# TensorE's counts and ordinals in an expert loop: one load of twelve side by side per round in place of ten single loads

## The chip, the cores and the metric

The program runs on one core of one Trainium2 chip. The metric is its device time in microseconds (us), median of the runs of one kernel; below is better.

## The reference, cut to what matters

The reference is a decoder block over 512 tokens of width 1024: attention and pooling, then a mixture of 32 experts of which every token takes four. The experts' part is what the change touches:

```python
logits = (hf @ router_w + router_b).astype(jnp.float32)
top_vals, top_idx = lax.top_k(logits, TOP_K)
...
counts = jax.ops.segment_sum(jnp.ones((A,), jnp.int32), e_flat, num_segments=N_EXPERTS)
...
    gu = xs @ w_gu[e] + b_gu[e]
    gate = jnp.minimum(gu[:, :D_FF], SWIGLU_LIMIT)
    up = jnp.clip(gu[:, D_FF:], -SWIGLU_LIMIT, SWIGLU_LIMIT)
    glu = gate * jax.nn.sigmoid(SWIGLU_ALPHA * gate)
    y = ((up + 1.0) * glu) @ w_down[e] + b_down[e]
```

Each expert has 8 MB of gate and up weights and 4 MB of down weights in float32, and sees only the tokens routed to it, whose number is known when the router has run.

## The kernel before

**Stages.** Up to about 265 us the kernel does the attention and pooling, the router, and the counting. Then a loop of 16 rounds takes two experts a round (s = 0 and s = 1), on every engine at once; experts are numbered 0 to 31 and rounds 0 to 15 below. After it the rows of all experts are gathered, summed and normed.

**Weights.** SyncE (SP) issues all weight transfers in one queue, 1 MB each: expert `e` uses `gu_slot_b` when it is even and `gu_slot_a` when it is odd, and both use the one `dn_slot`. Before a chunk's transfer SP waits until PE has used what stood there (semaphores `gu_part`, `gu_done`, `y_half`, `y_done`; lines 453 and 456), and until the third last transfer has landed (`AHEAD = 3`). Line 431 is the transfer of a gate and up chunk, 436 that of a down chunk; at most three are under way.

**Work by count.** PE tells three cases apart by an expert's count of tokens: over 32, a part with 64 columns (`pair_up`, line 1653, and `pair_down`, line 1685); a remainder of up to 32 tokens (`rest > 0`), a part with 32 columns (`rest_up`, line 1663, and `rest_down`, line 1698); over 96, a second wide part. Each stands in a `pe.If`. Semaphores count blocks over all experts, so PE also needs the ordinal of the expert's first block (`q`), of the next expert's first block (`q_next`) and the ordinal of its first result (`u`).

**Where the numbers come from.** VectorE (DVE) computes them into `counts_i`, one row of int32 on partition 0, with a region for each kind: the counts at 0, `Q_AT`, `U_AT`, `A_AT`, `Z_AT`, and `C_AT` for `rest`. The last write, line 1233, releases `ordinals_ready`, on which SP (line 494), PE, ScalarE (ACT) and GpSimd (POOL) wait. `take_x(1)` (line 1145, DVE) follows it and releases `xe_ready`, the wait of PE's first expert.

**PE's loop.** `value_load` (line 1718) reads one number into a register. `loads_of` calls it five times. It is called at the top of a round for expert s = 0, and in the middle of expert 0, behind its gate and up part and ahead of `turn_act(0)` (line 1671) and `turn_x` (line 1639), for expert s = 1. In the middle of expert s = 1 there are no loads.

The other engines read `counts_i` for themselves, and go on doing so in both kernels.

Of the kernel before, what the change touches and what calls it, by code (L numbers as in the profile page):

```python
# [9 lines left out]
I32 = mybir.dt.int32  # L10
U32 = mybir.dt.uint32
ALU = mybir.AluOpType
# [4 lines left out]
S = 512  # L17
# [10 lines left out]
NE = 32  # L28
# [6 lines left out]
NB = 4  # L35
# [23 lines left out]
Q_AT = NE + 2  # L59
U_AT = Q_AT + NE + 1  # L60
A_AT = U_AT + NE + 1
Z_AT = A_AT + NE + 1
C_AT = Z_AT + NE + 1
X_AT = C_AT + NE


class Count:
# [18 lines left out]
def hybrid_block(nc, x, positions, attn_norm_w, w_in, lambda_q1, lambda_k1, lambda_q2, lambda_k2,  # L86
# [3 lines left out]
    with ctx:  # L90
# [15 lines left out]
        iota_n = sb("iota_n", [P, BLK])  # L106
# [17 lines left out]
        def part(flat, at, *dims):  # L124
            n = int(np.prod(dims))
            v = flat[:, at:at + n]
            if len(dims) == 1:
                return v
            names = "abcd"[:len(dims)]
            return v.rearrange("p (%s) -> p %s" % (" ".join(names), " ".join(names)),  # L130
                               **dict(zip(names, dims)))
# [14 lines left out]
        sh = shared[:, :]  # L146
# [24 lines left out]
        count_f = part(sh, 8024, NE)  # L171
# [49 lines left out]
        row_id = sm[:, 161:162]  # L221
        edge = sm[:, 164:180]
        extra_e = counts_i[0:1, X_AT + 1:X_AT + 1 + MAX_EXTRA]
        ss_2 = sm[:, 130:134]
        rstd_2 = sm[:, 134:138]
        extra_base = sm[:, 138:138 + MAX_EXTRA]
# [689 lines left out]
        def _(dve):  # L916
# [255 lines left out]
            hot(0)  # L1172
            select_bias(0, 0)
            seq.tick(V.memset(counts_i[0:1, NE:NE + 2], 0))
            dve.wait_ge(first_sum, 1)
            seq.tick(V.tensor_copy(parts[:, 0, 0:2], ps[:, 6, 0:2]))
            seq.settle()
# [37 lines left out]
            seq.tick(V.reduce_sum(q_total[0:1, :], last, AX))  # L1215
            seq.settle()
            seq.tick(V.tensor_tensor(counts_i[0:1, C_AT:C_AT + NE], c_f[0:1, :], more[0:1, 2, :], ALU.subtract))
            seq.tick(V.tensor_scalar(counts_i[0:1, Q_AT + NE:Q_AT + NE + 1], q_total[0:1, :], float(NE), None, ALU.add))
            seq.tick(V.tensor_scalar(counts_i[0:1, U_AT + NE:U_AT + NE + 1], last[:, 1:2], float(NE), None, ALU.add))
            seq.tick(V.tensor_copy(counts_i[0:1, A_AT + NE:A_AT + NE + 1], last[:, 0:1]))  # L1220
# [7 lines left out]
            seq.tick(V.tensor_copy(counts_i[0:1, A_AT:A_AT + NE], more_sum[0:1, 0, :]))  # L1228
            seq.settle()
            seq.tick(V.tensor_copy(counts_i[0:1, U_AT:U_AT + NE], u_f[0:1, :]))  # L1230
            seq.tick(V.tensor_tensor(counts_i[0:1, Z_AT:Z_AT + NE], u_f[0:1, :], more_sum[0:1, 0, :], ALU.subtract))
            seq.settle()
            V.tensor_tensor(counts_i[0:1, Q_AT:Q_AT + NE], q_f[0:1, :], iota_n[0:1, 0:NE],
# [167 lines left out]
        def _(pe):  # L1401
# [312 lines left out]
            turn_x(0, 1, 1)  # L1714
            pe.wait_ge(ordinals_ready, 1)

            def pe_load(at, most):
                return pe.value_load(counts_i[0:1, bass.ds(at, 1)], min_val=0, max_val=most)

            def loads_of(e):  # L1720
                return (pe_load(e, S), pe_load(e + C_AT, 1), pe_load(e + Q_AT, NB * NE),
                        pe_load(e + (Q_AT + 1), NB * NE), pe_load(e + U_AT, 2 * NE))

            def expert(it, s, now):
                slot, e = 1 - s, it * 2 + s
                count, rest, q, q_next, u = now
                n_dn = it * 32 + (16 * s + 16)
                pe.wait_ge(xe_ready, it * 2 + (s + 1))
                for g in range(4):
                    for j in (2 * g, 2 * g + 1):  # L1730
                        pe.wait_ge(gu_loaded[slot][j], it * 16 + 16)
                    with pe.If(count > HB):
                        pair_up(slot, s, 0, g)
                    with pe.If(rest > 0):
                        rest_up(slot, s, g)
                    with pe.If(count > 3 * HB):
                        pair_up(slot, s, PAIR, g)
                    if g == 0:
                        sum_indices(it * 2 + (s + 2), it * 2 + (s + 3))
                    if g == 1:  # L1740
                        spread_parts(1 - s, it * 2 + (s + 3))
                after = loads_of(it * 2 + 1) if s == 0 else None
                with pe.If(count > HB):
                    turn_act(0, q + 1)
                turn_x(1 - s, it * 2 + (s + 2), it + (s + 1))
                pe.wait_ge(yr_ready, u + 1)
                for c in range(2):
                    pe.wait_ge(dn_loaded[c], n_dn)
                with pe.If(count > HB):
                    pair_down(s, 0, (0, 1), q + 1)  # L1750
                    turn_act(1, q + 2)
                    pair_down(s, 0, (2, 3), q + 1)
                with pe.If(count > 3 * HB):
                    turn_act(2, q + 3)
                    turn_act(3, q + 4)
                with pe.If(rest > 0):
                    turn_act(2, q_next)
                for c in range(2, 4):
                    pe.wait_ge(dn_loaded[c], n_dn)
                with pe.If(count > HB):  # L1760
                    pair_down(s, 0, (4, 5, 6, 7), q + 2)
                with pe.If(count > 3 * HB):
                    pair_down(s, 1, range(FT), q + 4)
                with pe.If(rest > 0):
                    rest_down(s, q_next)
                return after

            with pe.Fori(0, NE // 2) as it:
                after = expert(it, 0, loads_of(it * 2))
                expert(it, 1, after)  # L1770
            pe.wait_ge(extra_ready, 1)
            q_all = pe.value_load(counts_i[0:1, Q_AT + NE:Q_AT + NE + 1], min_val=0, max_val=NB * NE)
# [47 lines left out]
```

## Time and profile before

| what | value |
|---|---|
| device time, median of 3 runs | 1363.82 us (1363.39 to 1363.85) |
| profiled execution, its own time | 1358.46 us |
| profiled execution, span from first to last instruction | 1356.7 us |
| mean granted TensorE clock over the span | 0.941 |
| PE busy (matmul) | 1184.4 us, 87% of the span |
| DVE, ACT, POOL busy | 362.1, 245.1, 162.7 us |
| HBM read and written | 445.68 MB, 26.87 MB: 348 GB/s over the span |

The page names an engine's busy time and, in its part 4, the chain of work that ended last, followed back from the end: a step is either the work of an engine, a transfer, or "issue", time in which the engine waited for nothing that the profile shows. Instructions of an engine's own queue (register operations, loads of a register, branches, waits) are not counted as busy, but the trace lists them by line with "q" behind the engine's name; PE's stand under PEldq. The profiled execution is 5.4 us (0.4%) shorter than the median of the runs.

### The profile page before, as it was taken

How to read it: one execution, taken by the hardware profiler on the slowest of the kernel's cores; microseconds unless marked ns; L12 is line 12 of the kernel's file. 1: busy time of each engine (PE TensorE's matmuls, PEld its weight loads, DVE VectorE, ACT ScalarE, POOL GpSimd, SP SyncE). 2: the span in 40 equal slices, each digit the busy share in tenths (PEclk: the TensorE clock that was granted, in tenths of full speed). 3: DMA queues.
4: the chain of work that ended last, by engine and by line, in shares of the span. 5: the costliest groups of instructions: out<-in, count | busy, mean ns of one | idle time of the engine just before them, and what ended most of it. 6: DMA issues, size and time to landing. Idle time of an engine off the chain costs nothing.

```text
span 1356.7 us, 21883 instructions
## 1 busy us (share of the span) xinstructions
PE 1184.4 (87%) x6498; PEld 443.8 (33%) x6499; DVE 362.1 (27%) x933; ACT 245.1 (18%) x412; POOL 162.7 (12%) x215
## 2 busy tenths in 40 slices
PE   7999999299889989989988889998888999989971
PEld 3444554123322323323332223333222333333320
DVE  3115622621312112212212112123112132212255
ACT  2114510111111112112122012121111121121112
POOL 2543210100000100100010000000000000000002
PEclk9999999599989989989999889999898999999985
DMA  9910093448699999999989999999999999999983
GB/s 325 381 77 8 36 421 141 172 190 331 256 407 409 412 408 403 406 419 418 390 344 409 412 413 413 394 413 404 397 418 402 411 407 406 411 408 411 391 332 133
DMA packets 93991, 466.00 MB, mean 343 GB/s; under 512 B 11083, under 2 KB 11136, under 8 KB 61098
## 3 DMA queue, kind: packets, MB, share of 16 engines
q1 hardware_dynamic: 84080, 443.05, 81.3%
q0 software_dynamic: 7200, 17.06, 3.5%
q10 hardware_dynamic: 2682, 5.54, 1.2%
q8 instruction: 15, 0.25, 0.1%
q14 instruction: 14, 0.11, 0.0%
HBM read 445.68 MB, written 26.87 MB: 348 GB/s over the span
## 4 chain that ended last, share of the span: by engine, by line
DMA 46%; PE 43%; DVE 5%; issue 3%; ACT 2%; SPq 0%; POOL 0%; ACTq 0%; POOLq 0%; DVEq 0%
DMA gu_slot_b<-in_w_gate_up 16%; DMA gu_slot_a<-in_w_gate_up 15%; PE ps L1653 15%; DMA dn_slot<-in_w_down 12%; PE ps L1685 8%; PE ps L1435 4%; PE ps L1520 4%; PE ps L1663 2%; PE ps L1449 2%; PE ps L1698 1%; PE ps L1512 1%; PE ps L1671 1%; DMA ys_dram<-shared,small 1%; DVE gu_slot_b L1279 1%; ACT gu_slot_a L807 1%
## 5 line engine op out<-in xcount | busy, mean ns | idle before, releaser
L1653 PE MATMUL ps<-gu_slot_a,shared 128*64 128x512 f32 x1152 | 261.4, 596 | 0.0
L1685 PE MATMUL ps<-dn_slot,shared 128*64 128x512 f32 x1024 | 253.6, 637 | 0.5 <-issue 0.3
L1653 PE MATMUL ps<-gu_slot_b,shared 128*64 128x512 f32 x896 | 209.3, 608 | 0.0
L677 POOL DMA_INDIRECT ys_dram<-shared,small x45 | 46.3, 1028 | 819.8 <-ACT shared L863 819.8
L1653 PEld LDWEIGHTS ps<-gu_slot_a,shared 128*64 128x64 f32 x1152 | 79.0, 137 | 139.5 <-issue 136.1
L856 ACT ACTIVATE shared<-shared 128x256 f32<-128x256 f32 x77 | 32.1, 417 | 462.8 <-DVE shared L1151 462.8
L1685 PEld LDWEIGHTS ps<-dn_slot,shared 128*64 128x64 f32 x1024 | 74.0, 145 | 125.5 <-issue 122.8
L1133 DVE CAST small<-ps 128x3 bf16<-128x3 f32 x34 | 5.6, 164 | 379.8 <-PE ps L1625 379.6
L1653 PEld LDWEIGHTS ps<-gu_slot_b,shared 128*64 128x64 f32 x896 | 63.3, 139 | 108.8 <-issue 106.6
L856 ACT ACT_TABLE_LOAD x45 | 57.7, 1283 | 117.9 <-issue 117.7
L1151 DVE TENSOR_SCALAR shared<-ps 128x256 f32<-128x256 f32 x77 | 32.4, 421 | 160.4 <-PE ps L1653 156.6
L863 ACT ACTIVATE shared<-ps 128x512 f32<-128x512 f32 (+1 forms) x45 | 24.1, 535 | 264.5 <-PE ps L1685 264.3
L863 ACT ACT_TABLE_LOAD x45 | 57.7, 1283 | 59.9 <-PE ps L1698 57.4
L1167 DVE COPY shared<-ps 128x256 f32<-128x256 f32 x77 | 32.4, 421 | 118.2 <-PE ps L1671 118.1
L1663 PE MATMUL ps<-gu_slot_b,shared 128*32 128x512 f32 x512 | 63.2, 617 | 0.0
L1671 PE MATMUL ps<-ident,shared 128*128 128x128 f32 x154 | 35.7, 316 | 26.4 <-DVE shared L1162 14.7
L1435 PE MATMUL ps<-gu_slot_b,gu_slot_a 128*128 128x512 f32 x128 | 58.4, 611 | 0.1
L1520 PE MATMUL ps<-dn_slot,shared 128*128 128x512 f32 x128 | 57.5, 596 | 0.0
L658 POOL DMA_INDIRECT shared<-xn_dram,small x34 | 34.2, 1005 | 172.7 <-issue 131.2
L1698 PE MATMUL ps<-dn_slot,shared 128*32 128x256 f32 x832 | 49.2, 391 | 0.0
L1680 PE MATMUL ps<-bias_parts,shared 96*64 96x512 bf16 x64 | 15.5, 480 | 38.1 <-DMA dn_slot<-in_w_down 38.1
L1671 PEld LDWEIGHTS ps<-ident,shared 128*128 128x128 f32 x154 | 16.2, 147 | 94.3 <-issue 63.3
(250 smaller groups left out, 960.6 us busy)
## 6 DMA issues: line engine op xcount, KB each, us to landing
gu_slot_b<-in_w_gate_up SPq DMA_DIRECT2D x128, 1024.0 KB, 7.4
gu_slot_a<-in_w_gate_up SPq DMA_DIRECT2D x128, 1024.0 KB, 7.4
dn_slot<-in_w_down SPq DMA_DIRECT2D x128, 1024.0 KB, 7.9
ys_dram<-gu_slot_a SPq DMA_DIRECT2D x1, 10240.0 KB, 53.1
gu_slot_b<-in_w_in SPq DMA_DIRECT2D x4, 2048.0 KB, 17.6
gu_slot_b<-ys_dram SPq DMA_DIRECT2D x6, 1024.0 KB, 13.4
dn_slot<-in_w_out SPq DMA_DIRECT2D x1, 4096.0 KB, 32.3
shared<-in_x SPq DMA_DIRECT2D x4, 512.0 KB, 6.5
```

Of the source, the lines that this page charges most:

```text
L658: pool.indirect_dma_start(out=xg[0:n_rows, s, :], out_offset=None, in_=xn_dram, in_offset=bass.IndirectOffsetOnAxis(ap=idx_src[0:n_rows, s ...
L677: pool.indirect_dma_start(out=ys_quarters if rest else ys_halves, out_offset=bass.IndirectOffsetOnAxis(ap=idx_dst[:, s, u:u + 1], axis=0), ...
L856: nc.scalar.activation(s_t[:, h, :], g_t[:, h, :], ACT.Sigmoid, scale=ALPHA).then_inc(sig_ready, 1)
L863: nc.scalar.activation(y_rows[:, 1 if u else 0, 0:w], ps[:, 5 if u else 4, 0:w], ACT.Copy).then_inc(yr_ready, 1)
L1151: V.tensor_scalar(g_t[:, k % 2, :], ps[:, k, 0:SUB], LIMIT, None, ALU.min).then_inc(g_ready, 1)
L1435: mm = MM(ps[:, n % 4, :], h_t[:, j, P * i:P * i + P], w_in_sb[:, j, 512 * s:512 * s + 512], start=(j == 0), stop=(j == KT - 1))
L1520: mm = MM(ps[:, 2 * (i % 2) + half, :], cat_t[:, j, P * i:P * i + P], w_out_sb[:, j, 512 * half:512 * half + 512], start=(first and n == 0 ...
L1653: mm = MM(two_ways(ps[PAIR * r:PAIR * r + PAIR, bank, :]), bias_sel[:, s, :] if j < 0 else xe_t[:, j, first:first + PAIR], src[:, :, at:at ...
L1663: mm = MM(two_ways(ps[HB * r:HB * r + HB, 2, :]), bias_sel[:, s, 0:HB] if j < 0 else xe_t[:, j, PAIR:PAIR + HB], src[:, :, SUB * r:SUB * r ...
L1671: mm = TR(turned_act(k)[:, a, :], act_sb[:, k % 2, P * a:P * a + P], ident[:, :])
L1685: mm = MM(out[PAIR * r:PAIR * r + PAIR, :], act_t[:, 2 * u + c, a, PAIR * w:PAIR * w + PAIR], dn_slot[:, k, 2 * SUB * r:2 * SUB * r + 2 * ...
L1698: mm = MM(ps[HB * r:HB * r + HB, 5, 0:SUB], act_t[:, 2, k % 2, HB * (k // 2):HB * (k // 2) + HB], dn_slot[:, k, SUB * r:SUB * r + SUB], st ...
```

## The change

DVE writes the same numbers a second time, in another order, into `row_i`, 35 rows of four int32 side by side on partition 0: count, `rest`, `q`, `u` of expert 0, then of expert 1, and so on. In each round PE reads the twelve numbers of three experts (the round's two, and the one behind them for `q_next`) with one `pe.load` into twelve registers; round 0's load stands ahead of the loop, and that of the next round in the middle of expert s = 1, where there were no loads. Where an expert's five numbers were loaded, PE now takes the maximum with zero of five of these registers, into twelve other registers that also live through the loop. `counts_i` stays as it was.

```diff
+ROWS = NE + 3
...
+        row_i = part(sh, 8192, 4 * ROWS)[0:1, :].bitcast(I32)
...
             seq.tick(V.memset(counts_i[0:1, NE:NE + 2], 0))
+            row_fields = row_i.rearrange("p (e k) -> p e k", k=4)
+            seq.tick(V.memset(row_i[:, 4 * NE:4 * ROWS], 0))
+            seq.tick(V.tensor_copy(row_fields[:, 0:NE, 0], count_f[0:1, :]))
             dve.wait_ge(first_sum, 1)
...
             seq.tick(V.tensor_tensor(counts_i[0:1, C_AT:C_AT + NE], c_f[0:1, :], more[0:1, 2, :], ALU.subtract))
+            seq.tick(V.tensor_tensor(row_fields[:, 0:NE, 1], c_f[0:1, :], more[0:1, 2, :], ALU.subtract))
+            seq.tick(V.tensor_scalar(row_fields[:, NE:NE + 1, 2], q_total[0:1, :, None], float(NE), None, ALU.add))
...
             seq.tick(V.tensor_copy(counts_i[0:1, U_AT:U_AT + NE], u_f[0:1, :]))
+            seq.tick(V.tensor_copy(row_fields[:, 0:NE, 3], u_f[0:1, :]))
+            seq.tick(V.tensor_tensor(row_fields[:, 0:NE, 2], q_f[0:1, :], iota_n[0:1, 0:NE], ALU.add))
...
-            def pe_load(at, most):
-                return pe.value_load(counts_i[0:1, bass.ds(at, 1)], min_val=0, max_val=most)
-
-            def loads_of(e):
-                return (pe_load(e, S), pe_load(e + C_AT, 1), pe_load(e + Q_AT, NB * NE),
-                        pe_load(e + (Q_AT + 1), NB * NE), pe_load(e + U_AT, 2 * NE))
+            fields = [pe.alloc_register(f"pe_row{n}") for n in range(12)]
+
+            def load_rows(it):
+
+                pe.load(fields, row_i[:, bass.ds(it * 8, 12)])
+
+            bounded = [pe.alloc_register(f"pe_field{n}") for n in range(12)]
+
+            def field(n, most):
+                pe.reg_alu(bounded[n], fields[n], 0, ALU.max)
+                return pe.snap(bounded[n], min_val=0, max_val=most)
+
+            def row_of(s):
+                return (field(4 * s, S), field(4 * s + 1, 1), field(4 * s + 2, NB * NE),
+                        field(4 * s + 6, NB * NE), field(4 * s + 3, 2 * NE))
...
-                after = loads_of(it * 2 + 1) if s == 0 else None
+                if s == 1:
+                    load_rows(it + 1)
+                after = row_of(1) if s == 0 else None
...
+            load_rows(0)
             with pe.Fori(0, NE // 2) as it:
-                after = expert(it, 0, loads_of(it * 2))
+                after = expert(it, 0, row_of(0))
                 expert(it, 1, after)
```

## Rows read from the trace of the kernel before

**Rows 1.** Page, part 4; PE's own waits, whole span (total, times, longest).

```profile
DMA 46%; PE 43%; DVE 5%; issue 3%; ACT 2%; SPq 0%; POOL 0%; ACTq 0%; POOLq 0%; DVEq 0%
...
PE ps L1653 <- issue: 22.7, 13, 5.6
...
PE ps L1671 <- issue: 11.5, 5, 2.3
```

**Rows 2.** Windows: stretch, length, busy by engine, granted clock, DMA share, GB/s.

```profile
340.00:360.00 20.00, 18.19 (x96) 6.59 (x96) 6.39 (x15) 4.59 (x6) 1.01 (x1) 1.00 0.40 155
360.00:660.00 300.00, 270.94 (x1636) 92.20 (x1630) 63.42 (x169) 46.72 (x57) 23.02 (x23) 0.95 1.02 410
660.00:700.00 40.00, 35.44 (x221) 12.55 (x221) 13.31 (x33) 8.41 (x11) 3.02 (x3) 1.00 0.82 333
700.00:1260.00 560.00, 507.01 (x2974) 174.93 (x2965) 121.21 (x320) 91.09 (x112) 40.83 (x41) 0.95 1.02 408
1260.00:1280.00 20.00, 19.75 (x101) 7.00 (x100) 6.28 (x17) 2.12 (x3) 1.04 (x1) 1.00 0.97 383
```

**Rows 3.** SyncE's queue waits, 300 to 360, then 640 to 700 us.

```profile
SPq L456 <- PE ps L1685: 18.2, 2, 16.5
...
SPq L456 <- PE ps L1685: 14.5, 2, 12.2
```

**Rows 4.** Chain that ended last: start, length (us), what.

```profile
265.29 3.56 issue
...
294.26 2.31 issue
...
600.33 0.74 issue
...
623.84 2.29 issue
...
1187.60 3.21 issue
```

**Rows 5.** Timeline of PE (start, busy, op, idle before), from 1120 us.

```profile
1235.78 1.92 PE L1663 MATMUL ps<-gu_slot_a,shared 128*32 128x512 f32 x16
1237.63 0.44 PE L1671 MATMUL ps<-ident,shared 128*128 128x128 f32 x2
```

**Rows 6.** PE's queue by line: L1718 and L1768, 1185 to 1191 us; L1736, 1235 to 1237.

```profile
L1718 PEldq FUSED_REGOPS  x9: 46/151/156, 1187.1 to 1190.1; - x9
L1718 PEldq TENSOR_LOAD <-counts_i x5: 297/304/311, 1186.7 to 1189.7; - x5
...
L1768 PEldq ALU_OP  x1: 36/36/36, 1186.2 to 1186.2; - x1
...
L1736 PEldq COMPARE_BRANCH  x1: 208/208/208, 1235.8 to 1235.8; - x1
```

**Rows 7.** Timeline of DVE near 255 us; chain pieces near 263 us.

```profile
255.35 0.16 DVE L1176 CAST small<-ps 128x2 bf16<-128x2 f32 x1 [0.26 <-PE ps L1706]
...
262.62 0.06 DVE counts_i L1218
...
263.83 0.11 DVE counts_i L1231
```

**Rows 8.** Chain pieces of two experts' down part; window with its granted clock.

```profile
298.22 3.39 PE ps L1685 x8
...
627.77 1.72 PE ps L1685 x8
...
298.20:301.50 3.30, 3.30 (x10) 0.49 (x6) 2.79 (x6) 1.70 (x2) 0.00 (x0) 0.50 0.00 0
```

**Rows 9.** DMA queues, 0 to 255, 255 to 360, 1280 to 1357 us: q8.

```profile
q8 instruction: 6, 0.10, 0.2%
...
q8 instruction: 7, 0.11, 0.4%
...
q8 instruction: 2, 0.03, 0.2%
```

## The prediction

> **What bounds the kernel now.** I read the chain of work that ended last first. It is nearly half transfers and nearly half PE, with 3% of "issue", some 40 us in which PE had work and data and did not start; the table of waits puts most of it ahead of L1653, where an expert begins, and L1671, its middle [rows 1]. Those are the two places at which PE loads numbers. So there is something to win, but not all of it counts: the windows show which stretches the weight stream fills. From 360 to 660 us and again from 700 to 1260 the transfers' share is 1.02, 410 and 408 GB/s: there PE may be early or late and the end stays. Only before 360 (0.40 from 340 on) and from 660 to 700 (0.82) is the stream short of work, and 1260 to 1280 has 0.97 [rows 2]. In both holes SyncE waited for PE's down part, longest 16.5 and 12.2 us [rows 3]. What PE saves ahead of a hole moves the whole stream behind it.
>
> Then the gaps themselves, in the chain [rows 4]. A round's top costs 3.2 us behind narrow matmuls (1187.60) and 0.7 behind wide ones (600.33). The middle of an even expert costs 2.3 where narrow ones ran just before (294.26, 623.84). The first top, round 0, is the piece of 3.56 us at 265.29, which ends as PE starts at 268.85.
>
> Why so unequal is in PE's queue rows [rows 6]. Five loads start from 1186.7 to 1189.7, 0.75 apart: 0.30 is the load, the rest its register work and gaps. Five make 3.74 us. Against it stands what PE's array still has queued: the loop's last addition is at 1186.2, the array's end at 1187.60, so 1.4 us of cover. At 1235.8 the queue is at the branch behind sixteen narrow matmuls just as the first of them starts (1235.78); it runs 16 matmuls and 16 weight loads ahead, here 1.85 us of work, and some 3.5 with wide ones at the pace of 627.77, eight in 1.72 [rows 5, 6, 8].
>
> [...]
>
> **The change part by part.**
>
> *Five loads out, five register operations in, at each top and middle.* The trace has no row with a maximum on a register; the nearest is an addition, 36 ns [rows 6], some 0.1 us with the gap to the next. I take 0.5 us for five. Lower end 0.2, if several go into one instruction. Upper end: the register work that comes with every load today stays, 0.75 - 0.30 + 0.1 = 0.55 each, 2.8 us for five. At 0.5 a top or middle shrinks by 3.2 us, which is all of each gap.
>
> *One load of twelve.* No such row. Lower end: one load, 0.30 us, however many numbers. Upper end: twelve by 0.30, 3.6 us. I take 0.9, a load for each expert's four, nearer the low end because they lie side by side. In the loop it stands in the middle of an odd expert under 1.85 or 3.5 us of queued work, so it costs nothing; behind it in PE's queue stand `turn_act`, `turn_x` and the waits for weights. If it took 3.6 us, 2.1 us would show behind narrow matmuls and about 0.4 behind wide ones.
>
> [...]
>
> *Six DVE operations more,* all ahead of `ordinals_ready`. Two stand before a wait with 0.26 us of idle, and hide. Of the other four their twins take 0.06 to 0.11 us [rows 7]. I take 0.4 in all; ends 0 and 1.0 (six by 0.16, the longest of these rows, with nothing hidden). They delay SyncE, PE, ScalarE, GpSimd and `take_x(1)` alike.
>
> *Round 0's top.* Now: 0.4 (DVE) + 0.9 + 0.1 (load and gap) + 0.5 in place of 3.74, so **1.8 us** earlier. Nothing else is late: `xe_ready` came with the end of DVE's last work at 265.29, 3.56 us before PE's start [rows 4].
>
> *Round 0's middle.* The 2.31 us go: **2.3**. And behind it eight matmuls of L1685 took 3.39 us where the same eight take 1.72 elsewhere, because the granted clock was 0.50 there, the 1.2 GHz level, after the idle piece [rows 8]. Without the gap I expect 2.4 GHz: **1.7**. Sum before the first hole 5.8 us, and the stream from about 356 us on is that much earlier.
>
> *Round 5* lies ahead of the second hole: 0.74 + 2.29, **3.0 us**. The hole has (1.02 - 0.82) by 40 = 8 us, so it takes them. The stream from 700 us is 8.8 earlier.
>
> *Rounds 12 to 15.* The chain is PE's here, with four tops, two like 600.33 and two like 1187.60, 7.9 us of gaps [rows 4]. But the stream is full up to 1280 but for (1.02 - 0.97) by 20 = 1.0 us, and the last rows' loads, which the end waits for, queue behind the weights in it. So only **1.0 us** counts. In the other rounds' gaps (rounds 1 to 4 and 6 to 11) PE only waits longer for weights: 0.
>
> Sum: 5.8 + 3.0 + 1.0 = 9.8 us, 1358.5 to 1348.7 on the profiled execution. The median of the runs is 5.4 us above it. Taken off that, 1363.8 - 9.8 = **1354.0 us**.
>
> **Rivals.**
>
> *The load of twelve goes number by number,* 3.6 us. For: twelve addresses. Against: one instruction. Round 0's top is 0.9 us later instead of 1.8 earlier, the middle and the clock still bring 4.0, so 3.1; round 5 3.0 (its odd expert ran wide matmuls); the tail's gaps are still over 1.0. 7.1 us: 1356.7. Chance 0.12.
>
> *The second hole isn't there* in the unprofiled runs: they are 5.4 us longer, and if the stream is what is slower, SyncE waits less for PE there. Then only the first 5.8 count: 1358.0. Chance 0.10.
>
> *It doesn't take the work out:* the checks stay with every field, 2.8 us for five. Round 0's top 0.5 later, its middle 0.9 (clock unchanged), round 5 0.7 + 0.9, tail 1.0: 3.0 us, 1360.8. Against: the fields' code asks for a maximum only. Chance 0.10.
>
> *No difference:* another wait of PE, on DVE's activations, fills each gap. Against: an odd expert's middle behind narrow matmuls has no gap at all (1237.63 [rows 5]). 1363.8. Chance 0.05.
>
> [...] Chance 0.06.
>
> **How the numbers follow.** The forecast has 0.57. Range 1350 to 1361: below, all unknown costs at their low ends give 1.3 us more at round 0, and run differences the rest; above, it takes in the first three rivals. Left out are the last two and what lies below. About 0.2%, 2.7 us, is what a measurement of this kernel can tell from no change. Faster: 0.57 + 0.12 + 0.10 and most of the third rival (1360.8 is 3.0 below), 0.07, makes 0.86. Same: 0.05 + 0.03 = 0.08. Slower: 0.06.
>
> **What would show it.** L1718's 160 loads are gone and 17 loads of `row_i` stand in PE's queue, 0.3 to 1.5 us each. No "issue" piece over 0.3 us at the tops; PE starts expert 0 near 267.0; L1685 at round 0 in 1.7 us. The share in 660 to 700 is about 0.9; PE's waits for `dn_slot` grow in rounds 1 to 11; a new wait of PE for weights stands in rounds 13 to 15. Wrong: loads of twelve over 2 us, q8 packets between 360 and 1280, or a stream below 405 GB/s.

## The result, and the profile after

The kernel after takes 1348.93 us (median of six runs, 1346.53 to 1349.54), the one before beside it 1362.97 (1358.85 to 1363.85): 14.0 us between the medians, and a ratio of 0.9901 [0.9888, 0.9914], which is 13.5 us. The forecast was 1354.0, a gain of 9.8, with a range from 1350 to 1361. The direction was right, the gain is over a third larger, and the time lies 1.1 us below the range. Of the 5.1 us between forecast and result 4.2 are the gain, and 0.9 is the median of before, 1362.97 here and 1363.82 there. The profiled execution of the kernel after took 1346.53 us, with a span of 1344.7.

Lines of PE's part stand 9 further down in the kernel after: L1653 is L1662 there, L1671 is L1680, L1685 is L1694, L1698 is L1707. SyncE's L456 is L458.

Page of the kernel after, part 4 (shares of the chain):

```profile
DMA 59%; PE 31%; DVE 5%; issue 2%; ACT 2%; SPq 1%; POOL 0%; ACTq 0%; POOLq 0%; DVEq 0%
```

The chain was 46% transfers, 43% PE and 3% issue [rows 1]. Now it is 59% transfers, and issue is 2%. What was won at PE in the full stretches is handed to the stream: PE waits 57.2 us for `dn_slot` ahead of L1689, where it waited 38.1 at the same line of before, L1680. PE's own waits (total, times, longest), the first line in the kernel before, the others in the kernel after:

```profile
PE ps L1680 <- DMA dn_slot<-in_w_down: 38.1, 8, 5.9
...
PE ps L1689 <- DMA dn_slot<-in_w_down: 57.2, 13, 6.8
...
PE ps L1662 <- issue: 3.5, 1, 3.5
```

The 22.7 us of issue ahead of the start of an expert, in 13 places [rows 1], are 3.5 us in one place, round 0.

Chain of the kernel after, round 0 (start, length, what). The first four pieces are the four added DVE operations that lie on the path.

```profile
261.89 0.12 DVE shared L1223
262.02 0.04 DVE shared L1224
...
263.27 0.10 DVE shared L1238
263.37 0.11 DVE shared L1239
...
264.92 1.03 issue
265.95 6.01 PE ps L1662 x20
...
291.91 0.34 PE ps L1689 x2
292.25 1.72 PE ps L1694 x8
```

DVE's four cost 0.12 + 0.04 + 0.10 + 0.11 = 0.37 us. After DVE's last work PE starts in 1.03 us, where it took 3.56 [rows 4]. Neither of the two is the whole of PE's register work: in both kernels the loads begin when `ordinals_ready` is released, while DVE still does `take_x(1)`. From that release to PE's start it is 4.7 us before and 2.2 after. No issue piece stands before expert 0's down part, where 2.31 us stood [rows 4], and the eight matmuls that took 3.39 us [rows 8] take 1.72.

PE's queue in the kernel after, by line (count: shortest/median/longest ns).

```profile
L1730 PEldq TENSOR_LOAD <-shared x17: 847/853/1041, 263.8 to 1288.9; - x17
...
L1735 PEldq FUSED_REGOPS  x32: 140/158/170, 265.2 to 1253.3; - x32
```

One load of twelve numbers takes 0.85 us; the first, ahead of round 0, is the longest with 1.04. The five maxima are one or two fused instructions of 0.16 us.

Windows of the kernel after, with the columns of [rows 2].

```profile
340.00:360.00 20.00, 18.68 (x126) 5.89 (x127) 1.86 (x7) 3.76 (x4) 3.03 (x3) 1.00 0.59 224
360.00:660.00 300.00, 274.68 (x1621) 94.84 (x1621) 65.76 (x174) 47.72 (x60) 21.10 (x21) 0.95 1.02 410
660.00:700.00 40.00, 36.61 (x279) 12.79 (x277) 10.14 (x26) 9.09 (x11) 4.97 (x5) 1.00 0.91 368
700.00:1240.00 540.00, 485.90 (x2794) 166.19 (x2794) 119.87 (x316) 85.19 (x106) 36.99 (x38) 0.94 1.01 407
1260.00:1280.00 20.00, 19.20 (x115) 5.88 (x113) 2.22 (x8) 1.88 (x2) 1.20 (x2) 1.00 1.02 413
1280.00:1300.00 20.00, 10.42 (x64) 2.71 (x60) 11.64 (x14) 0.42 (x1) 1.05 (x1) 0.85 1.03 409
```

The first hole of the stream has gone from 0.40 to 0.59, the second from 0.82 to 0.91. From 1260 to 1300 the share is 1.02 and 1.03: no hole is left in the tail. SyncE's longest wait in 640 to 700 us, 12.2 us before [rows 3], is 8.9:

```profile
SPq L458 <- PE ps L1694: 11.1, 2, 8.9
```

In the tail the chain has changed hands. Before, it was PE's from 1040 us on but for short pieces, with the gaps at 1187.60 and 1250.86 in it. After, it is the stream's from 1090 us until the last weights land, and PE comes in only for the last half of a down part:

```profile
1256.26 7.52 DMA dn_slot<-in_w_down
...
1264.18 3.70 PE ps L1694 x16
```

Two causes had to be told apart for the 4.2 us of gain that the forecast missed: a stream that runs faster after the change, or gaps of PE that cost more than their length, or that count in more places.

### The profile page after: what moved, and what is told of

It reads as the page before. It is cut to its first block, busy times and chain, and to the rows that moved or that the text cites. A ratio compares the mean times of both kernels' runs of the same rounds, so it can differ in the third digit from the quotient of the medians.

```text
span 1344.7 us, 21346 instructions
## 1 busy us (share of the span) xinstructions
PE 1179.6 (88%) x6498; PEld 442.2 (33%) x6499; DVE 361.7 (27%) x939; ACT 245.2 (18%) x412; POOL 163.3 (12%) x215
## 4 chain that ended last, share of the span: by engine, by line
DMA 59%; PE 31%; DVE 5%; issue 2%; ACT 2%; SPq 1%; POOL 0%; ACTq 0%; POOLq 0%; DVEq 0%
DMA dn_slot<-in_w_down 19%; DMA gu_slot_a<-in_w_gate_up 19%; DMA gu_slot_b<-in_w_gate_up 18%; PE ps L1662 9%; PE ps L1694 5%; PE ps L1444 4%; PE ps L1529 4%; PE ps L1458 2%; PE ps L1672 1%; PE ps L1521 1%; DMA gu_slot_b<-ys_dram 1%; PE ps L1707 1%; DVE gu_slot_b L1288 1%; DMA ys_dram<-shared,small 1%; ACT gu_slot_a L809 1%
## 5 line engine op out<-in xcount | busy, mean ns | idle before, releaser
L1662 PE MATMUL ps<-gu_slot_a,shared 128*64 128x512 f32 x1152 | 261.5, 595 | 0.0
L1694 PE MATMUL ps<-dn_slot,shared 128*64 128x512 f32 x1024 | 256.3, 641 | 3.2 <-DMA dn_slot<-in_w_down 2.6
L1662 PE MATMUL ps<-gu_slot_b,shared 128*64 128x512 f32 x896 | 205.6, 600 | 0.0
L1662 PEld LDWEIGHTS ps<-gu_slot_a,shared 128*64 128x64 f32 x1152 | 79.0, 136 | 139.5 <-issue 136.1
L1694 PEld LDWEIGHTS ps<-dn_slot,shared 128*64 128x64 f32 x1024 | 74.5, 146 | 130.2 <-issue 127.4
L1662 PEld LDWEIGHTS ps<-gu_slot_b,shared 128*64 128x64 f32 x896 | 61.7, 137 | 110.0 <-issue 107.4
L1689 PE MATMUL ps<-bias_parts,shared 96*64 96x512 bf16 x64 | 15.7, 486 | 57.5 <-DMA dn_slot<-in_w_down 57.2
L1680 PE MATMUL ps<-ident,shared 128*128 128x128 f32 x154 | 36.2, 320 | 26.1 <-DVE shared L1164 17.9
L1707 PE MATMUL ps<-dn_slot,shared 128*32 128x256 f32 x832 | 51.6, 405 | 0.0
L1680 PEld LDWEIGHTS ps<-ident,shared 128*128 128x128 f32 x154 | 16.3, 149 | 94.6 <-issue 60.5
## 6 DMA issues: line engine op xcount, KB each, us to landing
gu_slot_b<-in_w_in SPq DMA_DIRECT2D x4, 2048.0 KB, 17.7
```

What stands on the lines that cost most here:

```text
L1662: mm = MM(two_ways(ps[PAIR * r:PAIR * r + PAIR, bank, :]), bias_sel[:, s, :] if j < 0 else xe_t[:, j, first:first + PAIR], src[:, :, at:at ...
L1680: mm = TR(turned_act(k)[:, a, :], act_sb[:, k % 2, P * a:P * a + P], ident[:, :])
L1694: mm = MM(out[PAIR * r:PAIR * r + PAIR, :], act_t[:, 2 * u + c, a, PAIR * w:PAIR * w + PAIR], dn_slot[:, k, 2 * SUB * r:2 * SUB * r + 2 * ...
L1707: mm = MM(ps[HB * r:HB * r + HB, 5, 0:SUB], act_t[:, 2, k % 2, HB * (k // 2):HB * (k // 2) + HB], dn_slot[:, k, SUB * r:SUB * r + SUB], st ...
```

## The experiments

Two names are used below. A round's **top** is where PE takes the numbers of an even expert, its **middle** where it takes those of the odd one. **e28** is expert 28, the even one of round 14.

### More traces of both kernels

Nothing is edited: the changed kernel again, timed, and the kernel before again, twice.

> The changed kernel itself, timed beside the kernel before on the same chip, as the base of the three runs after it. If the profiled executions are typical of the runs, it is 12.0 us faster than the kernel before, 0.9912. If the unprofiled runs gain more than the profiled pair, 14 us, 0.990.

> The kernel before once more, one profiled execution. Its runs spread over 7 us (1358.9 to 1366.4), those of the changed kernel over 3, and the profiled execution of before stands at the low end. Theory 'clock': behind a gap of 2 to 4 us at a round's top or middle the granted clock sometimes falls to 1.2 GHz for one block, which costs 1.6 us each time; in the first profile it fell in round 0's middle and ahead of expert 30. Then this execution shows another number of such falls in rounds 0, 5 and 12 to 15, and its time follows them by about 1.6 us each. Rival 'stream': the falls are the same and the weight transfers are slower, at under 405 GB/s between 700 and 1240 us.

> The same again, for a third execution. Theory 'clock': time and number of falls of the clock behind gaps go together over the three. Rival 'stream': time and GB/s go together.

The changed kernel took 1348.78 us (five runs, 1347.84 to 1350.11), 0.9906 [0.9884, 0.9927]; the two executions of the kernel before took 1363.96 and 1360.99, amid others from 1357.2 to 1366.4. With five traces the span can be cut at the same events in each, read from the rows of the single instructions: the start of the DVE conversion of [rows 7] (L1176, L1181 after), and the end of the last matmul of experts 1, 9, 11, 23 and 31. Each number is a difference of two of these times.

```
us                             before (three traces)      after (two)       mean saved
start of DVE's conversion      255.4   254.7   254.6      254.6   255.7       -0.3
to the end of e1 (round 0)     103.1   101.5   101.7       96.3    96.3        5.8
e1 to e9 (rounds 1 to 4)       241.8   243.3   243.5      241.9   242.3        0.8
e9 to e11 (round 5)             86.1    87.7    87.6       82.8    82.8        4.3
e11 to e23 (rounds 6 to 11)    368.5   369.5   367.6      370.3   370.2       -1.8
e23 to e31 (rounds 12 to 15)   271.5   275.3   274.0      269.5   269.4        4.2
e31 to the end                  30.3    30.3    30.4       29.3    30.1        0.6
```

The stream is not faster: 408 GB/s from 700 to 1240 us in each trace of before, 407 in both of after. Round 0 gives, on average, the 5.8 us that were forecast. The surplus is in round 5 (4.3 where 3.0 were counted) and in rounds 12 to 15 (4.2 where 1.0 was), and the three traces of before differ most in that last stage. The second one, in the chain (start, length, what), and behind it the second gap of the tail in the first trace, the one that the forecast was made from:

```profile
623.07 2.28 issue
...
628.31 1.96 PE ps L1685 x8
...
1189.41 3.21 issue
1192.62 7.05 PE ps L1653 x20
...
1255.66 3.23 issue
1258.89 5.75 PE ps L1653 x20
```

```profile
1250.86 3.20 issue
1254.06 5.63 PE ps L1653 x20
```

The second trace in windows at the same places:

```profile
1191.00:1200.00 9.00, 7.38 (x26) 2.46 (x28) 0.10 (x1) 1.50 (x2) 0.99 (x1) 0.62 1.01 417
1258.00:1264.00 6.00, 5.11 (x18) 1.72 (x20) 0.00 (x0) 1.28 (x1) 0.99 (x1) 0.72 1.01 422
1260.00:1280.00 20.00, 19.75 (x97) 6.88 (x95) 6.33 (x17) 3.40 (x4) 1.04 (x1) 0.91 0.94 379
1280.00:1300.00 20.00, 20.00 (x119) 6.15 (x115) 1.40 (x7) 1.88 (x2) 2.25 (x3) 1.00 0.87 340
```

At both narrow tops of the tail (the issue pieces of 3.2 us) the next twenty matmuls take 7.05 and 5.75 us, where 3.87 to 4.06 is usual, and the granted clock is 0.62 and 0.72 in the windows: part of them at the 0.50 of [rows 8]. In the records of all eighteen traces the granted clock has only two values, 1.00 and 0.50. A fall, below, is a stretch at 0.50. Where the forecast and the expectations write 2.4 and 1.2 GHz, the traces give these two shares. For the rate they give this: at 1.00 the second of two bf16 matmuls of 512 columns starts 0.224 us behind the first (the run with matmuls in the gap, below), 2.3 columns a ns. In the first trace the block behind the first of the two gaps had taken 4.06 us (at 1190.81), but the one behind the second took 5.63, and the granted clock is 0.91 from 1240 to 1260: it had fallen there too, on the chain itself. In round 5's middle the second trace has 1.96 us for eight matmuls, against 1.72 [rows 8], and the whole part took 1.5 us more. The forecast counted such a fall in round 0 alone. Its own trace shows two where PE bounds the kernel, in round 0 and at the top of round 15, and the second was overlooked; the other two traces have none in round 0, and have it in round 5 and at the tops of both rounds 14 and 15. The end of the span shows it too: the stream's share is 0.94 and 0.87 from 1260 to 1300, so the hole in the tail is 1.6 + 3.0 us in the second execution, where the first trace had 1.0. One window of 20 us is narrow for that. Over the last 120 us of the stream, in the first and second trace of before and in the first of after:

```profile
1180.00:1300.00 120.00, 113.09 (x712) 38.63 (x714) 24.52 (x65) 18.90 (x23) 10.27 (x11) 0.99 1.00 405
...
1180.00:1300.00 120.00, 113.06 (x690) 38.31 (x688) 24.11 (x65) 18.93 (x24) 10.27 (x11) 0.96 0.98 394
...
1180.00:1300.00 120.00, 106.10 (x628) 34.71 (x624) 34.01 (x74) 17.06 (x21) 8.72 (x10) 0.95 1.02 410
```

The third trace of before has 401 GB/s, the second of after 410. Measured against 410, the three of before lack 1.5, 4.7 and 2.6 us of transfers (an estimate from these rates). So already in its own trace the forecast's hole was larger than the 1.0 us that it read, and the holes grow with the falls.

The fall is seen in one place that can be read from the trace alone: from its first to its last up matmul e28 takes 15.0, 18.0 and 16.7 us in the three traces, e30 16.6, 16.7 and 16.7. Both take 15.0 in each trace of after. What stands beyond 15.0 is 1.6, 4.7 and 3.4 us; taken off the 2.1, 5.8 and 4.6 us that the last stage saves against the mean of after, it leaves 0.5, 1.1 and 1.2. That takes each fall as counting in full here, which is argued and not shown. That the rest is near the forecast's 1.0 us is chance: the forecast did not leave out a fall to get it, but read a hole from a trace with a fall in it.

### The ten single loads put back, round by round

The changed kernel, with the five single loads issued again (their results unused) at the top and the middle of some rounds; round 0, round 5, rounds 12 to 15 and rounds 1 to 4:

```diff
+            def old_loads(it, e):
+                def five():
+                    for at, most in ((0, S), (C_AT, 1), (Q_AT, NB * NE), (Q_AT + 1, NB * NE), (U_AT, 2 * NE)):
+                        pe.value_load(counts_i[0:1, bass.ds(e + at, 1)], min_val=0, max_val=most)
+                with pe.If(it <= 15):
+                    with pe.If(it > 11):
+                        five()
...
                 after = row_of(1) if s == 0 else None
+                if s == 0:
+                    old_loads(it, it * 2 + 1)
...
             with pe.Fori(0, NE // 2) as it:
+                old_loads(it, it * 2)
```

> The changed kernel, with the ten single loads of before added again in round 0 alone, ahead of the new register work. Theory 'ahead of a hole everything counts': in the two profiled executions the stream behind round 0 stands 7.6 us apart, so this kernel is 6.9 to 7.7 us slower than the changed one (the first block of round 0 starts under the same wait and a part of the difference was there before the loop). Prediction's terms: 5.8. Rival 'PE's time counts alike in every round': 14 / 16 = 0.9 us.

> The same loads in round 5 alone. Theory 'ahead of a hole everything counts': 3.0 to 3.2 us slower than the changed kernel. Rival 'the second hole is not there in the unprofiled runs': 0 to 1. Rival 'alike in every round': 0.9.

> The same loads in rounds 12 to 15 alone. The prediction gave 1.0 us for these four rounds, since the weight stream is full there. From the two profiled executions, where the distance grew from 9.7 to 12.1 us over expert 30: 2.4 us slower than the changed kernel. Rival 'PE's gaps count in full here': 7.9 us.

> The changed kernel with the ten single loads added again in rounds 1 to 4 alone, where the weight stream is full. Theory 'only what lies ahead of a hole or in the tail counts': 0, at most 1 us slower than the changed kernel, although the added gaps are over 12 us. Rival 'PE's time counts alike in every round', or 'the added branches and code cost by themselves': 3 us or more.

Measured, against the 1348.8 us of the change: round 0 1355.85 (0.9961 [0.9943, 0.998]), 7.1 more; round 5 1354.54 (0.9947 [0.9928, 0.9966]), 5.8 more; rounds 12 to 15 1356.05 (0.9955 [0.9939, 0.9971]), 7.3 more; rounds 1 to 4 1348.47 (0.9915 [0.9896, 0.9933]), none. The place decides, as the forecast had it: ten loads for each of four rounds cost nothing where the stream is full, and ten in round 0 cost 7.1. The run with rounds 1 to 4 was on another chip than the change's second measurement, and by the two ratios it is 1.2 us slower, inside both intervals; its trace settles it, with 241.9 us for rounds 1 to 4 as in the change, although the clock falls behind one top and one middle there. The sizes are no measure of the old loads, because here they come on top of the branches and of the register work of the change: the gaps at the narrow tops of rounds 14 and 15 are 4.4 and 4.8 us in place of 3.2. Two expectations missed for this and for the clock. Round 5 was to cost 3.0 to 3.2 us and cost 5.8; in its trace the gaps of top and middle are 1.5 and 3.1 us, and a fall of 1.7 stands behind the middle. Rounds 12 to 15 were to cost 2.4 and cost 7.3. That shows that the tail is not free, and does not size it.

### Half of the change at a time

A cleaner pair: the tops, or the middles, of all 16 rounds as before the change, and the other half as after.

```diff
+            def loads_of(e):
+                return (pe_load(e, S), pe_load(e + C_AT, 1), pe_load(e + Q_AT, NB * NE),
+                        pe_load(e + (Q_AT + 1), NB * NE), pe_load(e + U_AT, 2 * NE))
...
-                after = expert(it, 0, row_of(0))
+                after = expert(it, 0, loads_of(it * 2))
```

and for the middles

```diff
-                after = row_of(1) if s == 0 else None
+                after = loads_of(it * 2 + 1) if s == 0 else None
```

> The tops of the 16 rounds as before the change (five single loads each), the middles as in the change. Theory (each gap costs itself where PE is the limit, and the clock's fall behind the gap on top): over the change 2.5 to 2.9 us in round 0, 0.7 in round 5, and 4.2 in rounds 12 to 15 with the clock falling behind the tops of rounds 14 and 15: 7.1 to 7.8 us, 1356.0 to 1356.5 beside a change at 1348.8. Rival (rounds 12 to 15 give back only the gap that the stream doesn't hide, 1.0 us as predicted): 4.2 to 4.6 us, about 1353.2.

> The middles of the 16 rounds as before the change (five single loads each), the tops as in the change. Theory: 2.3 us in round 0 and the clock's fall behind it in one execution of three (0.6 on average), 2.3 us in round 5 and 1.0 for the fall at 625, nothing in the others, where the gap is either hidden by a queue of matmuls or by the stream: 5.5 to 6.2 us over the change, about 1354.6. Rival (a middle has a gap of 2.3 us in rounds 12 to 15 as well, once the tops are narrow no more): 2 to 4 us more, over 1357.

With the old tops 1355.72 us (nine runs, 0.9964 [0.9953, 0.9974]), 6.9 more than the change. With the old middles 1356.24 (twelve runs, 0.9958 [0.9943, 0.9973]), 7.4 more, and a spread from 1352.9 to 1359.6. The forecast's terms make 3.2 + 0.7 + 1.0 = 4.9 for the tops (3.2 and not 1.8 in round 0, since DVE's operations and the load of twelve stay in this run) and 2.3 + 1.7 + 2.3 = 6.3 for the middles. The traces tell where the rest lies: over those of the change, round 0, round 5 and rounds 12 to 15 are longer by 3.3, 1.0 and 2.9 us with the old tops, and by 3.8, 4.0 and 1.9 with the old middles. So the misses are the tail, where the forecast had 1.0 us for both halves together, and round 5's middle, 4.0 in place of 2.3. The two sum to 14.3 us; the whole change is 13.5 by its ratio, and 12.8 by that of its second measurement.

The chain with the old tops, at round 0 and in the tail:

```profile
264.41 4.62 issue
269.03 5.73 PE ps L1662 x20
...
1181.81 3.43 issue
1185.24 4.06 PE ps L1662 x20
...
1245.80 3.52 issue
1249.32 5.40 PE ps L1662 x20
```

Here too the narrow tops have 3.4 to 3.5 us of issue, and behind one of the two the clock falls (5.40 us for the twenty matmuls, against 4.06). This execution took 1353.28, the shortest of its nine. In round 0 PE starts 4.62 us after DVE's last work, not 3.56, since the load of twelve comes on top.

The chain with the old middles, round 0 and round 5:

```profile
290.01 2.47 issue
...
294.92 2.56 PE ps L1694 x8
...
618.54 2.45 issue
...
623.95 1.88 PE ps L1694 x4
```

Both gaps of 2.5 us have a fall behind them: eight matmuls in 2.56 us in round 0, four in 1.88 in round 5. From its gap to its end the down part takes 14.9 and 14.7 us, where 13.2 is usual. In the three traces of before, the same places show one fall of three in round 0 and two of three in round 5.

### PE kept busy in the gap

If the fall is what costs, it must go when PE has work in the same gap. The run with the loads added in rounds 12 to 15, with two matmuls behind each of the five loads at the tops of rounds 14 and 15; nobody reads their result.

```diff
                         pe.value_load(counts_i[0:1, bass.ds(e + at, 1)], min_val=0, max_val=most)
+                        if warm:
+                            for _ in range(2):
+                                MM(ps[:, 3, :], ones_h[0:3 * NE, :], bias_parts[:, 0:512], start=True, stop=True)
```

> The run with the ten single loads added back in rounds 12 to 15, and with two matmuls of 512 columns, whose result nobody reads, issued behind each of the five loads at the tops of rounds 14 and 15, so that PE is not idle there. Theory (behind a gap of 4 us the clock falls, and the fall costs 1.6 us in round 14 and 2.3 us in round 15, as in the run without the matmuls): no clock below 1 behind these two tops, the first block of e28 and of e30 back at 15.0 us from 16.6 and 17.3, and a time lower by 3 to 4 us than that run's 1356.05, about 1352.5. Rival (the gap itself costs, the clock is its companion): the gap is filled but as long as before, and the time stays at 1356.0, or 0.5 us above it for the last two matmuls of each set.

The chain without them, and its window from 1180 to 1250 us:

```profile
1179.63 4.39 issue
1184.02 5.66 PE ps L1662 x20
...
1246.11 4.80 issue
1250.90 6.34 PE ps L1662 x20
```

```profile
1180.00:1250.00 70.00, 61.39 (x380) 20.93 (x380) 14.88 (x39) 12.78 (x16) 6.00 (x6) 0.97 1.01 410
```

and with them:

```profile
1184.71 4.06 PE ps L1662 x20
...
1249.58 4.06 PE ps L1662 x20
```

```profile
1180.00:1250.00 70.00, 66.74 (x416) 22.09 (x410) 14.87 (x39) 13.27 (x17) 6.00 (x6) 1.00 1.01 410
```

The granted clock is 1.00 in place of 0.97, and the twenty matmuls behind each top take 4.06 us in place of 5.66 and 6.34. The next wanted work starts 4.1 us after the end of the last in both places, against 4.4 and 4.8 (over three traces of each, the two gaps together are 8.4 us with the matmuls and 8.5 without), and e31 ends 3.1 us earlier. But the medians stand level: 1355.87 (0.9964 [0.9949, 0.9978]) against 1356.05. Both kernels were therefore run again:

> The kernel of old_r12_15 once more, for a second trace and six more times beside those of the run with the matmuls on the same chip. If the clock falls behind the gaps of rounds 14 and 15 in each execution: a first block of e28 of 16.6 and of e30 of 16.7 to 17.3 us, in place of 15.0, and 1356.0. If it falls only in some: one of the two blocks at 15.0 us, and times that spread over 4 us.

> The kernel of old_r12_15_warm once more. The first trace had both blocks at 15.0 us and ended 3.1 us before the trace without the matmuls, while the medians stood level (1355.87 and 1356.05). Theory (the falls cost 3 to 4 us): over twelve times of each the run with the matmuls is 2 us lower or more, and the first pair of medians was chance. Rival (what the falls cost is hidden elsewhere in most executions, or the matmuls put a fall in another place): the medians stay within 1 us, and the trace shows either waits for the stream in e28 to e31 or another fall behind 1184.

> One more trace of the kernel without the matmuls: from the end of e27 to the end of e31, 144.9 us in the first trace. Theory: 144.5 to 145.5, of which 3 to 4 us is the clock. Rival: 141 to 142 with no fall.

> One more trace of the kernel with the matmuls: from the end of the last wanted matmul of e27 to the end of e31, 140.9 us in the first trace. Theory: 140.5 to 141.5, no clock below 1 behind the tops of rounds 14 and 15. Rival: a fall at another place between 1184 and 1322, and over 142.5.

From the last wanted matmul of e27 to that of e31 the three traces without the matmuls have 144.9, 143.3 and 144.8 us, those with them 140.9, 140.2 and 141.1: 3.6 us less on average. All six blocks of e28 and e30 without them are at 16.6 to 17.7 us, all six with them at 15.0. So in the traces a fall costs 1.6 to 2.6 us, and it comes with PE's idleness, not with the loads. The times are another matter: 1355.05 without and 1355.41 with them this time, and over all executions a mean of 1355.9 (15) against 1355.3 (13), with an interval of the difference from -0.4 to 1.8. Without the two single executions, 1359.06 and 1353.60, the means differ by 0.2 us. The forecast of 2 us or more did not come. The traces show one reason. The kernel with the matmuls has one more branch around the loads, and from e23 to the end of e27 its traces take 136.5, 136.1 and 136.4 us against 134.4, 134.7 and 134.5: 1.8 us more in rounds 12 and 13, where its four gaps are 0.4 to 0.8 us longer each. The net of the two is 1.8 us, at the upper end of the interval. So the price of the falls is shown in six traces, while the times alone show no difference that is clear of noise; how much a fall costs the unprofiled executions stays open.

### Every gap of all traces

The eighteen traces show a gap of PE at many tops and middles, and the length of the matmuls behind it (round 0's top is left out, since its block has no length without a gap to compare with). Compared with the same block without a gap (15.0 us for a wide block of up matmuls, 13.2 for a narrow down part), they give:

```
gap ahead (us)    gaps    followed by a fall    cost of a fall (us)
0.7 to 2.1         70      0
2.27 to 2.33        15     8                    1.5 to 1.7
2.45 to 3.1         11    11                    1.5 to 1.7
3.2 to 4.8          24    22                    1.3 to 3.0
```

The middle of an even expert behind narrow matmuls, 2.3 us in before, lies where it falls in one execution and not in the next. In the full stretches a fall is free, like the gap: rounds 1 to 4 take 241.9 us in the run with the loads put back there, with two falls, and 241.9 in the change. The first trace of before has five more of them in rounds 2, 4, 7, 8 and 9.

### The load: its place, and its price across the 16-byte boundaries

First the load of twelve at the top of its own round, in place of the middle of the round before:

```diff
-                if s == 1:
-                    load_rows(it + 1)
...
-            load_rows(0)
             with pe.Fori(0, NE // 2) as it:
+                load_rows(it)
```

and then the same, with the row that it reads moved on by one 32-bit number, so that an expert's four numbers lie across a boundary of 16 bytes:

```diff
-        row_i = part(sh, 8192, 4 * ROWS)[0:1, :].bitcast(I32)
+        row_i = part(sh, 8193, 4 * ROWS)[0:1, :].bitcast(I32)
```

> The change with the load of twelve at the top of each round, where its numbers are read, in place of the middle of the round before. Theory: 0.85 us of load and 0.2 of fields stand at each top; behind a full queue of 32 they are hidden, and behind the narrow tops of round 5 and of rounds 12 to 15 there is a gap of 0.6 to 1.0 us, too short for the clock to fall and hidden by the stream: no more than 1 us slower than the change, 1348.8 to 1349.8. Rival (the place of the load matters, each gap costs its length): 3 to 4 us slower, as the run with the load off the grid at the top.

> The changed kernel with its rows of four numbers one int32 further on, so that no row begins at a multiple of 16 bytes, and the load of twelve at each round's top instead of the middle of the odd expert. Theory 'four numbers in one fetch': the load takes 0.85 us on the grid, and off it 2 us or more, toward twelve single fetches (up to 3.6 us); behind narrow matmuls tops show gaps of 1.5 to 3 us, and the kernel is 2 to 6 us slower than the changed one. Rival 'time by the count of numbers alone': the load takes 0.85 us as before, the tops behind narrow matmuls show 0.6 us, and the kernel is at most 1 us slower.

At the top, aligned: 1348.14 us (0.9902 [0.9886, 0.9918]), the same as the change. PE's queue shows the load at its price in the change:

```profile
L1730 PEldq TENSOR_LOAD <-shared x16: 847/862/1245, 264.5 to 1242.2; - x16
```

Across the boundaries: 1352.41 us (0.9938 [0.992, 0.9957]), 4.3 more than with the aligned load at the same place, and

```profile
L1730 PEldq TENSOR_LOAD <-shared x16: 2867/2895/4582, 264.8 to 1245.5; - x16
```

Twelve numbers take 0.86 us where each four lie between two boundaries of 16 bytes, and 2.9 us where they lie across one. In the first run the narrow tops have gaps of 0.8 to 1.1 us, and no fall behind them: what brings the time is that one short load replaces ten, and that it stands under queued matmuls brings nothing that could be measured. In the second the narrow tops have gaps of 2.9 to 4.5 us, and e28 and e30 take 16.7 us each.

## Why the prediction was wrong

**The bound, the two holes and the place: right.** Gains ahead of the two holes moved the stream, gains in rounds 1 to 4 were worth nothing (taken from the run with the loads put back), and PE waits for `dn_slot` 57.2 us now. The chain's hand-over in the tail was foreseen too: PE waits 2.8 + 0.8 us for weights from 1180 us on. One reading was off without harm: SyncE's longest wait ahead of the first hole was 19.6 us, for L1698, and not the 16.5 for L1685; both are PE's down part.

**Round 0: 5.8 forecast, 5.8 on average, in part by luck.** The top was forecast at 1.8 us and brought 2.1 to 2.2: 2.5 to 2.6 from the release of `ordinals_ready` to PE's start, less 0.37 for DVE's operations (0.4 forecast). The load was taken at 0.9 and took 1.04 here, the fields at 0.5 and took some 0.2, the low end that was named. PE started expert 0 at 265.95 with 267.0 forecast, of which 0.7 is that this execution came to DVE's part earlier. The term of 1.7 for the clock holds only for executions such as the first; in the other two traces of before there is no fall, and the mean is 0.6. That the sum is right all the same has two sources: the top, and the twenty matmuls that begin expert 0, which took 6.7 to 6.8 us in the three traces of before and 6.0 and 6.2 in those of after. Nothing was counted for them. They took 5.7 behind the longer gap of the run with the old tops, so it isn't the gap's length alone, and it wasn't tested further.

**The step that failed: rounds 12 to 15, "So only 1.0 us counts", and with it the 3.0 us of round 5.** The mechanism (PE's savings count only where the stream is short of work) held (0.8 us saved in rounds 1 to 4 and -1.8 in rounds 6 to 11, where the stream is full), but both terms were too small, because the price of the clock behind the gaps was put at nothing in them. For round 5 that took the first trace's clock for the kernel's. For the tail it also missed a fall in that very trace, 5.63 us in place of 4.06 at 1254.06. Round 5 measured 4.3, with a fall of 1.5 us behind its middle in two of three traces. Rounds 12 to 15 measured 4.2, of which 3.2 us is the mean of the falls behind the two narrow tops (1.6, 4.7, 3.4). What is left, 1.0 us, would be the gaps' own part, if each fall counts in full. The hole of 1.0 us, read from one window at 0.97, was too small for its own trace, where the stage saved 2.1 us, and it was a property of one execution: 4.6 us by the same two windows in the second. The two halves bear the place out: the tail is longer by 2.9 us with the old tops and by 1.9 with the old middles, where 1.0 was counted for all, and round 5 by 4.0 with the old middles, where 2.3 was. That the unprofiled executions pay the falls in full is not shown.

**A sign that was misread.** The profiled execution lay 5.4 us below the median of the runs. The forecast took that for a slower stream in the other runs, a rival against the second hole. No trace bears the slower stream out (408 GB/s from 700 to 1240 us in all three). Where PE bounds the kernel, the falls add up to 3.3, 6.2 and 4.9 us in the three profiled executions, which took 1358.46, 1363.96 and 1360.99 us: they follow the times, and can be some half of the differences. Part of the 5.4 us was the base, too: larger sets of runs of before, later, have medians from 1360.60 to 1361.88, not 1363.82. The traces can say that of the profiled executions; of the unprofiled ones only the total is known.

**Rivals.** The load of twelve does not take the time of twelve single ones where it is aligned (0.85 us), and nearly does where it is not (2.9 us, with 3.6 for twelve single ones of 0.30). The checks did not stay with the fields (one or two fused instructions of 0.16 us for five). Slower, at 0.06, did not come: the packets of queue q8 are 15 and 0.25 MB in both kernels, and none stands between 360 and 1270 us. No run shows what would bring such a packet into a round, so the 0.06 has nothing measured behind it. The second hole is there in all five traces.

**What is left open.** Rounds 6 to 11, where the stream is full, are 1.8 us longer after the change. It is not a steady cost: the runs with the loads in rounds 12 to 15, which are alike up to there, show 370.2, 368.2 and 370.3 without the matmuls and 368.6, 370.3 and 368.4 with them. Two values 2 us apart, in the same kernel; what chooses between them was not found. Summed up, 5.8 + 4.3 + 4.2 + 0.8 + 0.6 - 1.8 - 0.3 = 13.6 us, beside 12.8 and 13.5 by the two ratios.

**The queue ahead of PE.** The forecast read from one place that PE's queue runs 16 matmuls and 16 weight loads ahead [rows 5, 6]. The traces of before bear it out for narrow matmuls: the branch behind a block of sixteen (L1736) starts 0.02 us after the first of them, in all 33 such blocks of each trace, and behind twenty 16 have yet to start, 13 times of 13. Each matmul has its weight load ahead of it: at the branch of 1235.80 the first four of the sixteen loads have started. Behind sixteen wide matmuls the branch (L1734) comes at 0.02 us too, in 46 blocks of each trace; behind twenty, 18 have yet to start in 17 places and 20 in 8. Sixteen narrow ones take 1.92 us (1235.78), sixteen wide ones 3.58 (277.79). With the old tops PE's gaps behind wide matmuls are 0.7 to 1.0 us in nine places, those behind narrow ones 3.4 to 3.5 in four.

## What to carry to other kernels

A gap on PE counted here where PE is the limit and not where the stream is: the ten loads put back cost 7.1 us in round 0, and nothing in rounds 1 to 4. In the traces a gap of 2.3 us or more cost 1.3 to 3.0 us beyond its length, in some executions, for the granted clock of 0.50 behind it. When gaps of 2 to 4 us are to be removed, look at the length of the matmuls behind each of them, in more than one trace of the kernel before, add the falls' mean to the sum, and let the range reach to all of them. A profiled execution that lies well below the median of its runs, as here, is a reason to take more traces. Here twelve numbers that PE reads together took 0.85 us side by side and aligned to 16 bytes, 2.9 across the boundaries, and would take 3.6 as single loads of 0.30: try that placement first. After that it mattered little where the one load stood (1348.14 us at the top, 1348.78 in the middle).

## What was not expected of the hardware

One load into twelve registers takes 0.85 us aligned and 2.9 across the boundaries: the price of three single loads of 0.30, and of ten. Only these two placements were tried. Five maxima on registers come out as one or two fused instructions, 0.2 us with their gaps. Behind one and the same gap of 2.3 us the granted clock stays at 1.00 in one execution and is at 0.50 for a while in the next, 8 times in 15; a fall costs 1.3 to 3.0 us. Two matmuls behind each single load kept it away in all six places. And the full stream's own stretch, rounds 6 to 11, came in two lengths 2 us apart (368.2 to 368.6 and 370.2 to 370.3 us) in six traces that are alike up to there.
